# Norms and rotations of the 37 query and key chunks taken out of PSUM during the projections of an attention layer

### What is the reference?

```python
def rms_norm(x, g):
    xf = x.astype(jnp.float32)
    y = xf * lax.rsqrt(jnp.mean(xf * xf, axis=-1, keepdims=True) + EPS)
    return (y * g.astype(jnp.float32)).astype(x.dtype)
...
        dq, dk, dv, cq, ckv, kr = jnp.split(h @ w_in, OD_SPLITS, axis=-1)
        dk = rms_norm(dk.reshape(bsz, n, DA_HEADS, 2, DA_DIM), da_k_norm)
        dv = dv.reshape(bsz, n, DA_HEADS, 2 * DA_DIM)
        kv = (rms_norm(ckv, mla_kv_a_norm) @ mla_w_ukv).reshape(bsz, n, MLA_HEADS, MLA_NOPE + MLA_V)
        k_nope, v = jnp.split(kv, [MLA_NOPE], axis=-1)
        k_nope = rms_norm(k_nope, mla_k_norm[:MLA_NOPE])
        kr = rms_norm(kr, mla_k_norm[MLA_NOPE:])
        if rope is not None:
            dk = apply_axial_rope(dk, *rope[0])
            kr = apply_axial_rope(kr, *rope[1])
...
        dq = rms_norm(dq.reshape(bsz, n, DA_HEADS, 2, DA_DIM), da_q_norm)
        q = (rms_norm(cq, mla_q_a_norm) @ mla_w_uq).reshape(bsz, n, MLA_HEADS, MLA_NOPE + MLA_ROPE)
        q_nope = rms_norm(q[..., :MLA_NOPE], mla_q_norm[:MLA_NOPE])
        q_rope = rms_norm(q[..., MLA_NOPE:], mla_q_norm[MLA_NOPE:])
        if rope is not None:
            dq = apply_axial_rope(dq, *rope[0])
            q_rope = apply_axial_rope(q_rope, *rope[1])
```

### What does the change do?

Phases 9, 10 and 11 become one phase. The order of the products is queries, keys, latents, values, then the second projections. A chunk's product goes to one of two pairs of PSUM banks as before. ScalarE copies it to one of four buffers (`ebuf`) and squares it from PSUM (for the second projections VectorE squares); after the *next* product TensorE makes the rotated copy (bank 5) and the sum of the squares (banks 6 and 7, one pair for all); ScalarE makes the root and VectorE norms and rotates the chunk in place. SyncE stores the finished chunk. The latents are summed in the same manner, normed during the value products, and split into `Lh`, `Ll` there. The reading back of raw chunks, and GpSimd's squares and cosines, are gone. The matmuls of the sums and rotations are still fp32. Tables and buffers of earlier phases (`gcol`) are shared to make room.

```diff
-            stages += [("qk1", 8, 1), ("dv1", 4, 1), ("lat1", 4, 1), ("uq1", 6, 1), ("uk1", 4, 1), ("uv1", 4, 1), ("out1", 8, 0)]
+            stages += [("qk1", 8, 1), ("lat1", 4, 1), ("dv1", 4, 1), ("uq1", 6, 1), ("uk1", 4, 1), ("uv1", 4, 1), ("out1", 8, 0)]
...
+        def pe_sums(pe, x):
+
+            name, n, cc, kind, m, use, chunk = x
+            if kind == "rows":
+                return
+            w, e, z = chunk_width(x), STORED.index(x) if kind == "unit" else 0, SQUARES.index(x)
+            span = UNITS[m][2] if kind == "unit" else P
+            if kind == "unit" and UNITS[m][4] is not None:
+                _, _, _, _, r, rv = UNITS[m]
+                if rv == 0:
+                    pe.wait_ge(sig("un_mat"), 4)
+                pe.wait_ge(sig("un_raw"), m + 1)
+                if rv:
+                    pe.wait_ge(sig("un_sin"), rv)
+                nc.tensor.matmul(ps[:, 5, :], rotg[:, r, :], ebuf[e % 4][:, 0:LAT], start=True, stop=True).then_inc(sig("un_rot"), 1)
+            pe.wait_ge(sig(f"gemm_evac{cc}"), use + 2)
+            first, last = (True, True) if kind == "unit" else (m in (0, 4), m in (3, 5))
+            if first:
+                z = sum(ROOTS.index(y) < len(ROOTS) and QKV.index(y) < QKV.index(x) for y in ROOTS)
+                if z:
+                    rooted_by(pe, z - 1)
+            z = SQUARES.index(x)
+            for b, (t0, t1) in enumerate(((0, 512), (512, w))):
+                if t1 > t0:
+                    ins = nc.tensor.matmul(ps[:, 6 + b, 0:t1 - t0], ones if span == P else blk, usq[z % 2][:, t0:t1], start=first, stop=last)
+            ins.then_inc(sig("un_ss" if kind == "unit" else "la_ss"), 1)
...
+        def pe_qkv1(pe):
+
+            for q, x in enumerate(QKV):
...
+                if name == "uq1" and x[4] == 17:
+                    pe.wait_ge(sig("la_lo"), 6)
+                    pe.wait_ge(sig("la_hi"), 6)
+                pe_chunk(pe, x)
+                if q:
+                    pe_sums(pe, QKV[q - 1])
...
         def act_qkv1(act):
...
+            def taken(x):
+
+                name, n, cc, kind, m, use, chunk = x
+                w = chunk_width(x)
+                act.wait_ge(sig("gemm_done"), chunk + 1)
+                if kind == "latent":
+                    nc.scalar.activation(latent(Lr, m), pairbank(cc, w), ACT.Copy).then_inc(sig("la_sq"), 1)
+                else:
+                    e = STORED.index(x)
+                    stored_free(act, e)
+                    ins = nc.scalar.activation(ebuf[e % 4][:, 0:w], pairbank(cc, w), ACT.Copy)
+                    if kind == "rows":
+                        ins.then_inc(sig(f"gemm_evac{cc}"), 1)
+                        return
+                    ins.then_inc(sig("un_raw"), 1)
+                    if m > 16:
+                        return
+                z = SQUARES.index(x)
+                if z >= 2:
+                    summed_by(act, z - 2)
+                nc.scalar.activation(usq[z % 2][:, 0:w], pairbank(cc, w), ACT.Square).then_inc(sig(f"gemm_evac{cc}"), 1)
...
+                rs = urs[y % 2][:, 0:w]
+                nc.scalar.activation(rs, banks(6, 2, w), ACT.Ln, scale=1.0 / (UNITS[m][2] if unit else 512 if m == 3 else 256),
+                                     bias=epsc[:, 0:1]).then_inc(sig("un_root" if unit else "la_root"), 1)
+                rooted_by(act, y)
+                nc.scalar.activation(rs, rs, ACT.Exp, scale=-0.5).then_inc(sig("un_rec" if unit else "la_rec"), 1)
...
+            def unit(x):
+
+                m, y, e = x[4], ROOTS.index(x), STORED.index(x)
+                _, w, span, gain, r, rv = UNITS[m]
+                v, rs, t0 = ebuf[e % 4], urs[y % 2], 0
+                if r is not None:
+                    q, t0 = usin, LAT
+                    dve.wait_ge(sig("un_rot"), rv + 1)
+                    if m:
+                        dve.wait_ge(sig("un_done"), m)
+                    nc.vector.tensor_tensor(q[:, :], ps[:, 5, :], sin, ALU.mult).then_inc(sig("un_sin"), 1)
+                    nc.vector.scalar_tensor_tensor(ucos[:, :], v[:, 0:LAT], vec[:, gain:gain + 1], cos, ALU.mult, ALU.mult)\
+                        .then_inc(sig("un_cos"), 1)
...
+                    nc.vector.tensor_tensor(q[:, :], q[:, :], ucos[:, :], ALU.add).then_inc(sig("un_add"), 1)
+                    dve.wait_ge(sig("un_add"), rv + 1)
+                dve.wait_ge(sig("un_rec"), m + 1)
+                if r is not None:
+                    ins = nc.vector.tensor_tensor(v[:, 0:LAT], q[:, :], rs[:, 0:LAT], ALU.mult)
+                if w > t0:
+                    ins = nc.vector.scalar_tensor_tensor(v[:, t0:w], v[:, t0:w], vec[:, gain:gain + 1], rs[:, t0:w], ALU.mult, ALU.mult)
+                ins.then_inc(sig("un_done"), 1)
...
+            n0 = S["qk1"][0]
+            for n in range(n0, S["out1"][0] + 1):
+                if n - n0 < 16:
+                    load_ada(sp, ADA_IN0 + n - n0, ada1)
+                if n < S["out1"][0]:
+                    load_slab(sp, n + 2, 0)
+                for x in STORED:
+                    if x[1] == n - 1:
+                        store_chunk(sp, x)
...
-        def sp_units(sp):
-
-            for v in range(len(UNITS) + 2):
-                if v < len(UNITS):
-                    w = UNITS[v][0]
-                    if v >= 4:
-                        sp.wait_ge(sig(f"ustore{v % 4}"), 16 * (v // 4))
-                    sp.dma_start(qn[v % 4][:, 0:w], scr["chunks"][v, :, 0:w]).then_inc(sig(f"un_in{v % 4}"), 16)
-                if v >= 2:
-                    u = v - 2
-                    w = UNITS[u][0]
-                    sp.wait_ge(sig("un_done"), u + 1)
-                    sp.dma_start(scr["chunks"][u, :, 0:w], qn[u % 4][:, 0:w]).then_inc(sig(f"ustore{u % 4}"), 16)
```

More of the change, by code:

```diff
@@ L141 @@
         12: ((1, 1), (1, 2)), 13: ((1, 3), (1, 0))}
[L145 removed]
+SHARED = {"out_done": ("x_in0", 16), "mkr_in": ("x_in2", 16), "dn_z": ("gate_exp", 4), "dn_w": ("edges", 6),
           "dn_r6": ("gate_hi", 1), "dn_tx0": ("silu_c", 1), "dn_tx1": ("gate_rows", 1), "dn_qk": ("gates_done", 1),
@@ L288, in build @@
         lam = tile(whole, "lam", [8])
-        gcol = tile(whole, "gcol", [5, NT, 48])
-        bet = tile(whole, "bet", [NT, 16])
-        dts = tile(whole, "dts", [NT, 32])
+        gone = tile(whole, "gone", [36 * 48])
+        gcol = gone[:, 0:30 * 48].rearrange("p (x t n) -> p x t n", x=5, t=NT)
+        bet = gone[:, 30 * 48:32 * 48].rearrange("p (t n) -> p t n", t=NT)
+        dts = gone[:, 32 * 48:36 * 48].rearrange("p (t n) -> p t n", t=NT)
+        rotg = gone[:, 0:4 * P].rearrange("p (r n) -> p r n", r=4)
+        usin, ucos = gone[:, 4 * P:4 * P + LAT], gone[:, 4 * P + LAT:4 * P + 2 * LAT]
         ps = whole.enter_context(nc.psum_tensor("ps", [P, 8, 512], f32))
@@ L305, in build @@
         diag = cst[:, C_DIAG:C_DIAG + P]
+        arow1 = [cst[:, at:at + 256] for at in (C_UF, C_LATER)]
         strict = (cst[:, C_LATER:C_LATER + P], cst[:, C_EARLIER:C_EARLIER + P])
@@ L338, in build @@
             with ExitStack() as s2:
-                latr = tile(s2, "latr", [7, T])
-                lato = [tile(s2, f"lato{j}", [T]) for j in range(2)]
                 with ExitStack() as s3:
[L342 to L353, removed]
+                    Lr = tile(s3, "Lr", [4 * LAT + 2 * T])
+                Ll, Lh = tile(s2, "Ll", [4 * LAT + 2 * T], f32r), tile(s2, "Lh", [4 * LAT + 2 * T], f32r)
+                ebuf = [tile(s2, f"ebuf{j}", [T]) for j in range(4)]
+                usq, urs = ([tile(s2, f"{n}{j}", [T]) for j in range(2)] for n in ("usq", "urs"))
+                ada1 = [tile(s2, f"adb{j}", [2048]) for j in range(2)]
         with ExitStack() as st:
@@ L986, in build @@
         UNITS = []
[L987 to L990, removed]
+        for first, n, w, span, gain, r in ((0, 8, LAT, 64, V_DAQ, 0), (8, 8, T, 64, V_DAK, 1), (36, 1, T, 64, V_MKR, 3),
+                                           (16, 8, LAT, P, V_MQN, None), (24, 4, LAT, 64, V_MQR, 2), (28, 8, T, P, V_MKN, None)):
+            for m in range(n):
+                UNITS.append((first + m, w, span, gain, r, sum(x[4] is not None for x in UNITS)))
@@ L991, in build @@
         ROTATING = (V_DAQ, V_DAK, V_MQR, V_MKR)
[L993 to L1003, removed]
-                if v >= 2:
[L1005 to L1010, removed]
+        QKV = []
@@ new lines, in build @@
+        for name in ("qk1", "lat1", "dv1", "uq1", "uk1", "uv1"):
+            for i in range(S[name][1]):
+                for cc in range(1 if (name, i) == ("lat1", 3) else 2):
+                    m = 2 * i + cc
+                    kind = "rows" if name in ("dv1", "uv1") else "latent" if name == "lat1" and m < 6 else "unit"
+                    QKV.append((name, S[name][0] + i, cc, kind, m if kind != "unit" else sum(x[3] == "unit" for x in QKV),
+                                S[name][2] + i, S[name][3] + m))
@@ new lines, in build, with chunk_width, latent, summed_by @@
```

(242 more changed lines are left out.)

94 lines of the change are left out of this document (1 added, 93 removed).

### What did one profiled run look like?

How to read it: one execution, slowest core, us unless ns; L and a number is a source line. 1 busy time by engine, 2 the same in 40 slices (tenths; PEclk the granted TensorE clock), 3 DMA queues, 4 the chain that set the end, 5 groups by cost and what they waited for, 6 DMA issues and landing times.

```text
span 3181.4 us, 42366 instructions
## 1 busy us (share of the span) xinstructions
PE 2816.8 (89%) x16424; PEld 2247.0 (71%) x16424; DVE 990.6 (31%) x1717; ACT 1080.6 (34%) x1831; POOL 999.6 (31%) x480
## 2 busy tenths in 40 slices
PE   6999999586888598999999989988649998989999
PEld 4788888474755486888888858967216665867877
DVE  2655510656566102111111120010636564021111
ACT  3343321445464313211212141123335556142221
POOL 2122221625254522222222222223530003434443
PEclk8999999796989799999999989999779998999999
DMA  6344442211020510211111134415452230212222
GB/s 247 116 163 158 150 159 91 93 61 70 21 80 21 175 63 27 73 60 66 53 67 55 51 139 173 147 69 195 140 187 59 65 84 14 93 66 101 97 94 80
DMA packets 121689, 312.12 MB, mean 98 GB/s; under 512 B 11088, under 2 KB 42320, under 8 KB 115280
## 3 DMA queue, kind: packets, MB, share of 16 engines
q1 hardware_dynamic: 94848, 271.55, 25.3%
q10 hardware_dynamic: 26704, 38.68, 3.3%
HBM read 251.20 MB, written 58.98 MB: 97 GB/s over the span
## 4 chain that ended last, share of the span: by engine, by line
PE 78%; DVE 7%; issue 4%; POOL 4%; ACT 4%; DMA 2%; POOLq 0%; SPq 0%; DVEq 0%; ACTq 0%
PE ps L508 19%; PE ps L509 18%; PE ps L510 18%; PE ps L1076 3%; PE ps L1052 3%; PE ps L1064 2%; PE ps L582 2%; PE ps L1042 1%; PE ps L885 1%; DVE ps L2199 1%; PE ps L598 1%; DVE Vall L2203 1%; POOL qsq L1953 1%; PE ps L682 1%; PE ps L1205 1%
## 5 line engine op out<-in xcount | busy, mean ns | idle before, releaser
L490 POOL TENSOR_TENSOR Wl<-raws,Wh 128x2048 fp32r<-128x2048 f32 (+3 forms) x140 | 600.7, 4291 | 1670.0 <-ACT Wh L484 1670.0
L508 PE MATMUL ps<-Hh,Wh 128*128 128x512 f32 (+1 forms) x2224 | 793.6, 357 | 46.1 <-DVE Hl L2058 15.6
L509 PE MATMUL ps<-Hl,Wh 128*128 128x512 f32 (+1 forms) x2224 | 786.0, 353 | 0.0
L510 PE MATMUL ps<-Hh,Wl 128*128 128x512 f32 (+1 forms) x2224 | 780.5, 351 | 0.0
L508 PEld LDWEIGHTS ps<-Hh,Wh 128*128 128x128 f32 x2224 | 423.8, 191 | 130.1 <-issue 51.1
L510 PEld LDWEIGHTS ps<-Hh,Wl 128*128 128x128 f32 x2224 | 422.6, 190 | 60.0
L509 PEld LDWEIGHTS ps<-Hl,Wh 128*128 128x128 f32 x2224 | 424.3, 191 | 54.3
L484 ACT ACTIVATE Wh<-raws 128x2048 fp32r<-128x2048 f32 (+3 forms) x140 | 247.9, 1770 | 469.2 <-PE ps L510 423.8
L2407 DVE SCALAR_TENSOR_TENSOR xT<-ps,mod,xT 128x512 f32 x96 | 60.6, 659 | 518.8 <-PE ps L510 518.8
L508 PE MATMUL ps<-Gh,Wh 128*128 128x512 f32 (+1 forms) x528 | 190.5, 361 | 17.7 <-DVE Gl L2427 17.7
L2424 DVE TENSOR_TENSOR hdb<-sgb,ps 128x768 f32<-128x768 f32 (+1 forms) x44 | 36.1, 821 | 498.3 <-PE ps L510 498.3
(11 more groups left out here) (347 smaller groups left out, 4428.6 us busy)
## 6 DMA issues: line engine op xcount, KB each, us to landing
raws<-in_slabs SPq DMA_DIRECT2D x234, 512.0 KB, 4.5
ada<-in_ada SPq DMA_DIRECT2D x32, 1024.0 KB, 5.0
adb<-in_ada SPq DMA_DIRECT2D x16, 1024.0 KB, 7.6
chunks<-obuf ACTq DMA_DIRECT2D x52, 256.0 KB, 2.1
chunks<-obuf ACTq DMA_DIRECT2D x52, 128.0 KB, 1.9
qn<-chunks SPq DMA_DIRECT2D x17, 384.0 KB, 3.5
chunks<-qn SPq DMA_DIRECT2D x17, 384.0 KB, 2.6
mst<-mix SPq DMA_DIRECT2D x16, 384.0 KB, 4.7
```

The lines of the kernel that those rows point to most:

```text
L490: nc.gpsimd.tensor_tensor(Wl[n % 2][:, 0:w], raw[n % 2][:, 0:w], Wh[n % 2][:, 0:w].bitcast(f32), ALU.subtract).then_inc(sig("slab_lo"), 1)
L508: nc.tensor.matmul(o, lhs(c)[0], rhs(c, t0, t1)[0], start=(s == 0), stop=False)
L509: nc.tensor.matmul(o, lhs(c)[0], rhs(c, t0, t1)[1], start=False, stop=False)
L510: last = nc.tensor.matmul(o, lhs(c)[1], rhs(c, t0, t1)[0], start=False, stop=(s == k - 1))
```

### How long did it take before?

| | |
|---|---|
| time, median of 3 (range) | 3189.18 us (3185.77 to 3192.36) |
| the profiled execution's own time | 3183.26 us |
| its span | 3181.4 us |
| mean granted TensorE clock | 0.935 |
| PE busy | 2816.8 us (89%) |
| PEld, DVE, ACT, POOL busy | 2247.0, 990.6, 1080.6, 999.6 us |
| DMA | 312.12 MB, 98 GB/s |
| chain that ended last | PE 78%, DVE 7%, issue 4%, POOL 4%, ACT 4%, DMA 2% |

### Faster or slower?

The edit saved 3.5% of the run time.

The changed kernel takes 3080.22 us (median of 4, 3072.01 to 3084.09) against 3190.61 us for the kernel before in all its runs up to here (median of 4, 3185.77 to 3192.36): 0.9648 of the time, 95% interval 0.9636 to 0.9661, about 110 us less. The forecast was 3086 us. In the two profiled executions the stretch that the change acts on, from the first product of queries to the first matmul of the attention, takes 538.9 us before (1847.46 to 2386.36) and 427.9 us after (1852.65 to 2280.55): 111 us less.

What follows compares the result with a forecast made beforehand. TensorE was taken to bound the products, but not the serial unit phase or the latents' gap; 180 us removed, less 65 of TensorE work and 12 of stalls, is about 103 less: 3086 us, 8 in 10 between 3066 and 3120.

Steps and rivals of the forecast that it cites:

- The phase of norms and rotations behind the last product goes: Unit phase, 2208 to 2371.7 us: a serial tail no product overlaps, about 163 us, removed as such.
- The gap goes in which the latents are normed and TensorE waits: Latents' norming, 2125 to 2142 us, TensorE busy 3.54 of 17 us: the change removes this gap, 17 us.
- The sums and rotations cost about 65 us at full clock: Sums and rotations, narrow ones and latents' sums included, stay on TensorE between products: about 65 us at clock 1.00.
- Some 12 us of new stalls in the second projections: Second projections: short products, the chunk's chain must keep pace through one pair of sum banks; some 12 us allowed.
- The wait before the attention stays as it is: From the last stored chunk to the first attention maxima: the wait of 18 us stays unchanged.
- The way to the other side: Merged products: ScalarE and VectorE lag, TensorE waits 3 us on 53 chunks, sums cost 100 us; about 3200 us; slower: 0.03.

### Why was the prediction right?

The main cause: before, 157 us of norms and rotations of the 37 query and key chunks ran after the last product, a chain through DMA, GpSimd, TensorE, ScalarE and VectorE that no product covered; now that work runs beside the products, and what is left of it on the path is TensorE's own 63 us. Three runs bear it out, against 3080.2 us for the change and 3190.6 us before. With each chunk finished in the turn of its own product instead of one product behind, 51 us of TensorE's waiting came back and the kernel took 3142.4 us. With the sums of squares made twice it took 3116.7 us, 34 us more by the ratios and 40 us in the traces, where the added matmuls are priced at 39: TensorE sets the pace. And with the reload of raw chunks alone left out of the old kernel a single run took 3163.8 us, only 30 us less, and the phase was still 130 us long. The reload was a part of the chain and not the whole of it; the wait for the stores (33 us of GpSimd's time in that run) was not taken out.

Of the 110 us, about 61 hang on the distance of one product. Merging the phases without that distance brought some 50 us: it removes the phase, and puts the waits for copy and square between the products instead. How much of these 50 us comes from the overlap that is left, and how much from GpSimd's work and the round trip being gone, no run separates.

Step by step:
- *The phase of norms and rotations behind the last product goes: 163 us.* Right in kind, 6 us too long. The phase was taken to begin at 2208 us, the edge of a window; the last product of before began at 2214.3 us, so it was 157 us.
- *The gap goes in which the latents are normed and TensorE waits: 17 us.* TensorE stood without products from 2120.7 to 2142.0 us before, 21.3 us; after, 3.3 us of waiting, for a conditioning block, remain there: 18.0 us. But the norming beside the products did this, not the order: with values before latents again the trace shows 4.1 us more, and the time, 3082.7 us, can't be told from the change's.
- *The sums and rotations cost about 65 us at full clock.* 63.2 us by the chain, at a granted clock of 1.00 in the windows of the second projections, after a mean of 0.76 in the old phase. The size was met by luck, as the written working does not give it: 86.9 us of busy time at a clock near 0.8 make 70 us at full clock for the 512-column records alone, and the narrow ones (13.8 us busy before) and the latents' sums bring it to over 80. What makes it less is that records overlap: a 512-column matmul shows two records of 0.59 us at full clock and takes 0.86 us of the path. The Trainium skill (FP8 and Floating Point Precision, TensorE Precision Notes) says that a true fp32 product takes four passes through the array, where the reduced form truncates its operands as it reads them. By that I estimate a 512-column fp32 matmul at four fp32r ones; the trace comes near it, with 0.86 us against 0.23 us from one fp32r matmul of 512 columns to the next.
- *Some 12 us of new stalls in the second projections.* This term was wrong: TensorE is busy for 20.00 of 20 us there and no sum waits. A chunk of 12 matmuls and its sum takes 12 x 0.23 + 0.86 = 3.6 us there, a wide key and its sum 3.4 us (2228.3 to 2231.7), and ScalarE needs 11 to 16 us of 20. One pair of sum banks is enough, as the root frees it while the next product runs: one root reads it from 2239.8 to 2240.7 us, and the next sum begins at 2241.9.
- *The wait before the attention stays as it is.* It was put at 18 us between two instructions of VectorE. From the last norm to the first matmul of the attention it was 14.7 us (2371.7 to 2386.4); after, from the last product, it is 18.9 us (2261.7 to 2280.6). The last two value blocks must wait for a buffer whose store is late: it was issued behind a chunk's store and slab loads on SyncE's queue, and took 7.67 us to land. That is 4 us given back; why the store was so slow no run shows.

The measured sum: 157 + 18 - 63 - 4 = 108 us, of the 111 us by which the traces are shorter from the first product to the attention. What is left over is in line with the 5 us right behind the old gap, in which 12 matmuls of the kernel before ran at half the clock, one in 0.43 instead of 0.23 us: 2.4 us. That the forecast of 103 us came so near is in part luck too, since the misses have both signs (6 and 4 us too many, 12, 2 and 1 too few).

The way to the other side that the prediction named, TensorE waiting some 3 us on each of 53 chunks and the sums at their full 100 us, was put at 3200 us; its own terms make 3189 - 180 + 159 + 100 = 3268 us. Nothing of it came: no sum, no rotation and no product of the second projections waited.

The Trainium skill (Perfetto Trace Analysis, Optimization Strategy) says that a kernel whose busiest engine changes from stage to stage may gain by interleaving those stages. The trace agrees on the gain: a stage in which TensorE was busy for 12 of 20 us lies now within one in which it is busy throughout. But no other engine was full in the old stage: over its 157 us TensorE was busy for 94.3 us, GpSimd for 85.0 and VectorE for 76.8, each waiting for the others.

### What carries over to other kernels?

A serial phase of small per-chunk work behind a run of products is worth what it takes, less its own work on the engine that bounds the products; price that work at the clock of the products, not at that of the phase. Put it one product behind, and the hand-overs between the other engines can cost nothing, as here, where each of them had less work per chunk than the product (ScalarE, the busiest, 15.8 of 20 us); put it directly behind its own product, and every copy and square becomes a wait, here 51 us. Before a reload is blamed for a slow phase, see what the engines in it still need without it: here the reload was 25 to 30 of 157 us, and without it GpSimd still worked for 89 us and VectorE for 98.

### What did the runs show of the hardware that was not expected?

In this kernel fp32 matmuls set between fp32r products cost no more than their own 0.86 us per 512 columns: their weight loads (about 0.19 us) stay hidden, and the granted clock stays at 1.00 (1920 to 2080 and 2180 to 2260 us). VectorE's 512-column sum of two SBUF operands took a mean of 1.58 us in the old kernel without its reload, where GpSimd was busy for 88 of 130 us, and 0.69 us in the changed kernel, where GpSimd has none of that work; no run isolates the cause. Two stores of value blocks, issued within a few microseconds of the 512 KB slab loads of the next stage, took 7.67 and 5.43 us to land, where a chunk's store of the same size (384 KB) took a median of 2.6 us: the end of the phase stands on them. All 16 stores of value blocks in the merged phase took a median of 5.0 us, so nearness to those loads need not be the reason; no run tests it.
